# Four pieces of the down projection moved into the up phase of a ConvFFN

**Profiler page.** The page is one execution under the profiler, slowest core; times in us unless marked ns, Lnnn a source line. Parts: engine busy times, 40 slices in busy tenths (PEclk is TensorE's granted clock), DMA queues, the critical chain, the costliest instruction groups (busy, mean ns, idle before and its releaser), DMA issues.

```text
span 3458.7 us, 50513 instructions; the slowest of 8 cores (3432.8 to 3458.7 us)
## 1 busy us (share of the span) xinstructions
PE 2806.4 (81%) x14844; PEld 1336.8 (39%) x14844; DVE 2493.9 (72%) x3997; ACT 1705.2 (49%) x2583; POOL 1217.0 (35%) x937
## 2 busy tenths in 40 slices
PE   2658872998989899898786788468988989889886
PEld 1324461443434344343333446323433434334332
DVE  1547735878888897886756675378879888897773
ACT  2336513655546465554435663245655556555552
POOL 2447613134233333432235763123324232332312
PEclk9788855999999999999997997579999999999998
DMA  9896273667677576765723114624545556454542
GB/s 184 132 159 137 61 179 109 166 158 206 175 183 198 160 205 153 202 171 150 206 79 133 65 48 109 190 76 128 183 131 170 153 156 185 137 166 140 153 152 91
DMA packets 173642, 513.72 MB, mean 149 GB/s; under 512 B 18032, under 2 KB 45808, under 8 KB 170352
## 3 DMA queue, kind: packets, MB, share of 16 engines
q1 hardware_dynamic: 160736, 438.87, 41.7%
q0 software_dynamic: 12640, 71.62, 13.7%
HBM read 525.41 MB, written 91.37 MB: 178 GB/s over the span
## 4 chain that ended last, share of the span: by engine, by line
PE 43%; DVE 23%; issue 11%; DMA 8%; ACT 7%; POOL 5%; another core or an unknown queue 2%; SPq 1%; DVEq 0%; ACTq 0%; POOLq 0%
PE P L551 18%; PE P L581 9%; PE P L524 6%; DVE R L1111 5%; PE P L455 4%; DVE R L1114 3%; DMA R<-mod_c 3%; DVE R L940 2%; DVE R L862 2%; PE P L433 2%; DMA R<-up_b 1%; DVE R L1059 1%; DMA R<-taps_b 1%; ACT L625 1%
## 5 line engine op out<-in xcount | busy, mean ns | idle before, releaser
L551 PE MATMUL P<-R 128*128 128x512 bf16 x5632 | 1283.1, 382 | 128.9 <-DVE ZT L1118 95.0
L551 PEld LDWEIGHTS P<-R 128*128 128x128 bf16 x5632 | 541.2, 98 | 820.0 <-issue 205.9
L757 ACT ACTIVATE R<-P,PV 128x512 f32<-128x512 f32 x704 | 537.7, 775 | 487.2 <-PE P L551 465.7
L581 PE MATMUL P<-R 128*128 128x512 bf16 x2816 | 643.8, 391 | 35.5 <-DVE ZT L1118 19.1
L1111 DVE SCALAR_TENSOR_TENSOR R<-P,PV,R 128x511 f32<-128x511 f32 x704 | 523.5, 744 | 119.3 <-ACT R L757 113.8
L1114 DVE SCALAR_TENSOR_TENSOR R<-P,PV,R 128x510 f32<-128x510 f32 x704 | 527.1, 749 | 75.0 <-DVE R L1111 2.3
L581 PEld LDWEIGHTS P<-R 128*128 128x128 bf16 x2816 | 281.8, 100 | 392.4 <-issue 84.4
L1263 POOL TENSOR_TENSOR R<-X,R 128x512 f32<-128x512 f32 x128 | 168.2, 1318 | 515.9 <-DVE R L932 515.9
L1270 POOL TENSOR_TENSOR X<-X,R 128x512 f32<-128x512 f32 x128 | 167.0, 1308 | 432.0 <-DVE R L940 369.7
L1212 POOL TENSOR_TENSOR SQ<-SQ 128x512 f32<-128x512 f32 x144 | 185.7, 1290 | 326.8 <-ACT SQ L617 186.5
L617 ACT ACTIVATE SQ<-X 128x1024 f32<-128x1024 f32 x128 | 134.6, 1054 | 264.5 <-POOL X L1270 145.1
(11 more groups left out here) (141 smaller groups left out, 3227.6 us busy)
## 6 DMA issues: line engine op xcount, KB each, us to landing
R<-up_b SPq DMA_DIRECT2D x352, 512.0 KB, 4.1
R<-down_b SPq DMA_DIRECT2D x256, 352.0 KB, 3.0
X<-x_fm SPq DMA_DIRECT2D x64, 512.0 KB, 9.6
X<-xs_s SPq DMA_DIRECT2D x64, 512.0 KB, 5.7
up_b<-up_c POOLq DMA_DIRECT2D x22, 1024.0 KB, 13.7
xs_s<-R SPq DMA_DIRECT2D x32, 512.0 KB, 7.1
out_fm<-R SPq DMA_DIRECT2D x32, 512.0 KB, 5.5
R<-mod_c POOLq DMA_DIRECT2D x12, 1024.0 KB, 22.2
```

The source lines that it names most:

```text
L551: mm = pe.matmul(P[:, 2 * (j % 2) + g, :], lhsT=WU[s][:, kc, g * 128:(g + 1) * 128], rhs=HTF[:, kc, :], start=kc == 0, stop=kc == 7)
L581: mm = pe.matmul(P[:, 2 * pair + m % 2, :], lhsT=WD[s][:, kc, :], rhs=AT[:, 11 * half + kc, :], start=half == 0 and kc == 0, stop=half == ...
L757: act.activation(out=ACC[:, n % 3, g, :], in_=P[:, 2 * (j % 2) + g, :], func=AF.Identity, scale=PV[:, l, PV_FW + 88 + jj:PV_FW + 89 + jj], ...
```

**Starting point.**

- median of 3 runs: 3454.84 us (3450.87 to 3466.36)
- span of the profiled execution: 3458.7 us
- PE busy: 2806.4 us (81%)
- DVE busy: 2493.9 us (72%)
- ACT busy: 1705.2 us (49%)
- POOL busy: 1217.0 us (35%)
- L551 (up matmuls): 1283.1 us busy, 128.9 us idle before, 95.0 of it until DVE ZT L1118
- L581 (down matmuls): 643.8 us busy, 35.5 us idle before
- chain that ended last: PE 43%, DVE 23%, issue 11%, DMA 8%, ACT 7%, POOL 5%

**Reference program.**

```python
h = rms_norm(x, ffn_pre_g[l]) * (1.0 + sc2) + sh2
u = causal_depthwise_conv(h @ ffn_up[l], ffn_conv_w[l], ffn_conv_b[l])   # 3 taps
ug, uv = jnp.split(u, 2, axis=-1)
y = (jax.nn.gelu(ug) * uv) @ ffn_down[l]
x = x + g2 * rms_norm(y, ffn_post_g[l])
```

**Change tried.** Down weights come in pieces of 8, 8 and 6 k-chunks per output chunk (before: two of 11), in 4 slots (before: 3). Pieces (m, p) = (0,0), (1,0), (0,1), (1,1) run after up steps 14, 16, 19 and 20. Output chunks 0 and 1 use banks 4 and 5, chunks 2 to 7 banks 0 to 5. The modulation quarters move from banks 4/5 to the bank SF of the statistics, and from steps 1, 5, 9, 13, 17, 21 to 3, 6, 9, 13, 17, 21.

```diff
-RT, RU, RD = 3, 3, 3
+RT, RU, RD = 3, 3, 4
-MQJ = [1 + q * 20 // (MQ - 1) for q in range(MQ)]
+MQJ = [3, 6, 9, 13, 17, 21]
+KP = ((0, 8), (8, 16), (16, 22))
+DNSEQ = [(0, 0), (1, 0), (0, 1), (1, 1), (0, 2), (1, 2)] + [(m, p) for m in range(2, 8) for p in range(3)]
+ND = len(DNSEQ)
+DNPOS = {mp: n for n, mp in enumerate(DNSEQ)}
+EARLYJ = {14: 0, 16: 1, 19: 2, 20: 3}
+DNBANK = [4, 5, 0, 1, 2, 3, 4, 5]
...
-    WD = [R4b[:, 6144 + 1408 * s:6144 + 1408 * s + 1408].rearrange("p (k n) -> p k n", k=11) for s in range(RD)]
+    WD = [R4b[:, 6144 + 1024 * s:6144 + 1024 * s + 1024].rearrange("p (k n) -> p k n", k=8) for s in range(RD)]
...
+            def piece(i, m, p, k0=None, k1=None):
+                a, b = KP[p]
+                k0, k1 = (a, b) if k0 is None else (k0, k1)
+                s, n = wd_load(i, DNPOS[(m, p)])
+                pe.wait_ge(l_wd[s], n)
+                for kc in range(k0, k1):
+                    if m < 3:
+                        pe.wait_ge(v_at, NJ * i + kc + 1)
+                    mm = pe.matmul(P[:, DNBANK[m], :], lhsT=WD[s][:, kc - a, :], rhs=AT[:, kc, :], start=kc == 0, stop=kc == NJ - 1)
+                if k1 == b:
+                    mm.then_inc(p_dn, 1)
...
-                        pe.wait_ge(a_yf, 8 * (i - 1) + 2 * (2 + j) + 2)
+                        pe.wait_ge(a_yf, 8 * (i - 1) + 2 * j + 4)
...
                     if j == 0 and more:
+                        if t > 0:
+                            pe.wait_ge(a_yf, 8 * i)
                         transposed(i + 1, 0)
                         transposed(i + 1, 1)
...
-                                mod_quarter(t * MQ + q)
-                for m in range(8):
-                    pair = (NJ + m // 2) % 2
-                    if m < 4 and m % 2 == 0:
-                        pe.wait_ge(v_zt, NJ * i + NJ - 1 + m // 2)
-                    elif m % 2 == 0:
-                        pe.wait_ge(a_yf, 8 * i + m - 2)
-                    for half in range(2):
-                        s, n = wd_load(i, 2 * m + half)
-                        pe.wait_ge(l_wd[s], n)
-                        for kc in range(11):
-                            if m == 0:
-                                pe.wait_ge(v_at, NJ * i + 11 * half + kc + 1)
-                            mm = pe.matmul(P[:, 2 * pair + m % 2, :], lhsT=WD[s][:, kc, :], rhs=AT[:, 11 * half + kc, :],
-                                           start=half == 0 and kc == 0, stop=half == 1 and kc == 10)
-                        mm.then_inc(p_dn, 1)
-                    if m == 0:
-                        if more:
-                            stat("fpre", i + 1)
-                        elif l + 1 < L:
-                            stat("pre", i + 1)
+                                mod_quarter(l, t, t * MQ + q)
+                    if j in EARLYJ:
+                        if EARLYJ[j] == 0:
+                            for key in (("out", i + 1, 7), ("out", i + 1, 6)) if more else ():
+                                pe.wait_ge(*freed(key))
+                            if t > 0:
+                                pe.wait_ge(a_yf, 8 * i)
+                        piece(i, *DNSEQ[EARLYJ[j]])
+                piece(i, 0, 2, 16, 21)
+                piece(i, 1, 2, 16, 21)
+                pe.wait_ge(v_zt, NJ * i + NJ - 1)
+                piece(i, 2, 0, 0, 7)
+                piece(i, 0, 2, 21, 22)
+                piece(i, 1, 2, 21, 22)
+                piece(i, 2, 0, 7, 8)
+                if more:
+                    stat("fpre", i + 1)
+                elif l + 1 < L:
+                    stat("pre", i + 1)
+                for m, p in DNSEQ[DNPOS[(2, 1)]:]:
+                    if p == 0 and m == 4:
+                        pe.wait_ge(v_zt, NJ * i + NJ)
+                    if p == 0 and m in (6, 7):
+                        pe.wait_ge(a_yf, 8 * i + m - 5)
+                    piece(i, m, p)
```

More of the change, by code:

```diff
@@ L98, in ring_order @@
             n += 1
-        m = 0
         for t in range(-1, NT):
+            m = 0
             i = l * NT + t
@@ L107, in ring_order @@
                     keys.append(("out", i + 1, OUTJ.index(j)))
-                if l + 1 < L and t >= 0:
-                    keys += [("mq", t * MQ + q) for q in range(MQ) if MQJ[q] == j]
             for key in keys:
@@ L149, in build @@
     up_d = din("up_c", [L, NJ, 128, 8, 256])
-    dn_d = din("down_c", [L, 16, 128, 11, 128])
+    dn_d = din("down_c", [L, 8, 128, 22, 128])
     taps_d = din("taps", [L, NG, 96, 16])
@@ L164, in build @@
     up_b = dscr("up_b", [L, NJ, 128, 8, 256])
-    dn_b = dscr("down_b", [L, 16, 128, 11, 128])
+    dn_b = dscr("down_b", [L, 8, 128, 22, 128])
     taps_b = dscr("taps_b", [L, NG, 96, 16])
@@ L326, in build @@
     v_zt = sem("v_zt")
+    p_mq = sem("p_mq")
+    v_mq = sem("v_mq")
     v_at = sem("v_at")
@@ L373, in wu_load, with wd_load, dn_done @@
         return n % RU, 16 * (n // RU + 1)
-    def wd_load(i, m):
-        n = 16 * i + m
+    def wd_load(i, n):
+        n = ND * i + n
         return n % RD, 16 * (n // RD + 1)
+    def dn_done(i, m):
+        return p_dn, ND * i + DNPOS[(m, 2)] + 1
     with nc.Block() as block:
@@ L394, in stat @@
                     pe.wait_ge(a_ln, same[-1] + 1)
+                if kind == "fpost" and i < (L - 1) * NT:
+                    pe.wait_ge(v_mq, MQ * (i + 1))
                 b0, nb = SUM0[(kind, i)], SUMS[kind]
@@ L525, in out_proj, with mod_quarter @@
                 mm.then_inc(p_ring, 1)
-            def mod_quarter(q):
-                out = bank(("mq", q))
+            def mod_quarter(l, t, q):
+                if q > 0:
+                    pe.wait_ge(v_mq, q)
+                if q % MQ == 0:
+                    i = l * NT + t
+                    last = ("fpost", i - 1) if t > 0 else ("A", i + NT - 1)
+                    pe.wait_ge(a_ln, ST[last] + 1)
                 pe.wait_ge(d_msq, 16 * (q + 1))
                 for kc in range(8):
-                    mm = pe.matmul(out[:, 0:1], lhsT=MSQ[:, kc, :], rhs=SCb[:, kc:kc + 1], start=kc == 0, stop=kc == 7)
-                mm.then_inc(p_ring, 1)
+                    mm = pe.matmul(SF[:, 0:1], lhsT=MSQ[:, kc, :], rhs=SCb[:, kc:kc + 1], start=kc == 0, stop=kc == 7)
+                mm.then_inc(p_mq, 1)
+            def piece(i, m, p, k0=None, k1=None):
[9 more added lines that the diff above has]
+                    mm.then_inc(p_dn, 1)
             def ffn(l, t):
@@ L780, in ffn @@
                 for m in range(8):
-                    bank = P[:, 2 * ((NJ + m // 2) % 2) + m % 2, :]
-                    act.wait_ge(p_dn, 16 * i + 2 * m + 2)
+                    bank = P[:, DNBANK[m], :]
+                    act.wait_ge(*dn_done(i, m))
                     p = PAIR0[("fpost", i)] + m // 2
@@ L893, in gated @@
                 if l > 0 and i % NT == 0 and tb == 0:
-                    v.wait_ge(p_dn, 16 * i)
+                    v.wait_ge(p_dn, ND * i)
                 v.wait_ge(*freed(kg))
@@ L1134, in ffn @@
                             if MQJ[q] == j:
-                                key = ("mq", t * MQ + q)
                                 s = t * MQ + q
-                                v.wait_ge(*ready(key))
-                                v.tensor_tensor(out=MOD[:, l + 1, s:s + 1], in0=out_bank(key)[:, 0:1], in1=PV[:, l + 1, PV_MB + s:PV_MB + s + 1],
-                                                op=ALU.add).then_inc(fb[RING[key][0]], 1)
+                                v.wait_ge(p_mq, s + 1)
+                                v.tensor_tensor(out=MOD[:, l + 1, s:s + 1], in0=SF[:, 0:1], in1=PV[:, l + 1, PV_MB + s:PV_MB + s + 1],
+                                                op=ALU.add).then_inc(v_mq, 1)
                 if l + 1 < L and not more:
-                    v.wait_ge(*freed(("mq", 47)))
-                    v.wait_ge(*freed(("mq", 46)))
+                    v.wait_ge(v_mq, 48)
                     scale_vectors(l + 1, True, True)
@@ L1230, in stage_quarter @@
                 if q > 0:
-                    g.wait_ge(*ready(("mq", q - 1)))
+                    g.wait_ge(p_mq, q)
                 g.dma_start(out=MSQ, in_=mod_d[1, q // 4, :, q % 4]).then_inc(d_msq, 16)
@@ L1252, in cast_job @@
                         g.wait_ge(k_dn[b], 16 * l)
-                    g.dma_start(out=dn_b[l, 2 * b:2 * b + 2].rearrange("j p k n -> (j p) (k n)"),
-                                in_=dn_d[l, 2 * b:2 * b + 2].rearrange("j p k n -> (j p) (k n)")).then_inc(k_dn[b], 16)
+                    g.dma_start(out=dn_b[l, b], in_=dn_d[l, b]).then_inc(k_dn[b], 16)
             def cast_jobs(l, t, part, parts):
@@ L1322, in mixer_in @@
                     else:
-                        g.wait_ge(p_dn, 16 * NT * l)
+                        g.wait_ge(p_dn, ND * NT * l)
                     g.memset(R4[:, 0:5120], 0.0).then_inc(g_zero, 1)
@@ L1445, in load_up, with load_dn @@
                 sp.dma_start(out=WU[s], in_=up_b[l, j]).then_inc(l_wu[s], 16)
-            def load_dn(i, m):
+            def load_dn(i, n):
```

(19 more changed lines are left out.)

**Effect.** The edit cost 1.7% of the run time.

The changed kernel took 3515.38 us in the median of 5 runs; the kernel before, run beside it, 3466.36 us. The ratio is 1.0168, 95% interval [1.0138, 1.0199]: 1.7% slower, about 58 us. In some executions one die of the chip ran at a lower clock: the two medians count them, the ratios and the times given for the experiments leave them out.

The account below looks back on a forecast made before the run. In 12 of 16 tiles VectorE's chain from the last product was taken to bound the seam. 19 us lost there against 18 us gained in each layer's last two tiles came close to nothing: 3454 us, range 3420 to 3485.

Parts of the forecast that it names:

- Both places of the loss: Two small costs at the transposes: statistics moved about 0.9 us, matmuls slowed perhaps 0.7 us; 12 x 1.6 = 19 us lost.
- the saved TensorE time does not shorten 12 of the 16 tiles: Seam between tiles: VectorE's chain hangs on the last product, so the 4.8 us saved become idle time at the transposes.
- the order at the turn, "about 0.9 us": Down phase's start: bank 0 closes after 12 matmuls of other banks, moving statistics and VectorE's chain by about 0.9 us.
- the clock at the transposes, "perhaps 0.7 us": After TensorE's wait of 5 to 7 us ahead of the full first half, slower matmuls cost perhaps 0.7 us.
- what the last tiles give back, "18 us": Each layer's last two tiles, without that normalisation: tile 6 gives back 4.8 us, tile 7 about 4; 2 x 8.8 = 18.
- the pieces cost nothing in the up phases of the full tiles: Up steps 14 to 20: 32 of 176 down matmuls per tile, 6.9 us, fit TensorE's idle time; no cost expected.

**Why the prediction was wrong.**

The forecast was 3454 us, no change, range 3420 to 3485. Measured were 3515.38 us, ratio 1.0168. Both places of the loss were named, but its size was far too small, for the forecast left the clock out at the one place and took it too small at the other.

**The main cause.** The change moves matmuls of the down phase into gaps that TensorE has in the up phase, but what ends last between two tiles is VectorE's chain: last product, statistics, the next tile's input, the normalisation of a later convolution. The change created two idle stretches of TensorE. One stands at the turn from the up phase to the down phase, in all 16 tiles (0 to 15, eight per layer), ahead of the product of step 20, the last but one; the other ahead of the next tile's transposes, in 12 of 16 tiles. Behind both the granted clock was 0.50 (1.2 GHz), and 16 matmuls there took 5.4 to 5.6 us instead of 3.6, on the path of VectorE. A core spent 728.4 us at that clock, before the change 604.3. With only the order at the turn repaired the kernel took 3475.82 and 3485.53 us. With TensorE also kept busy ahead of the transposes, all four pieces still in the up phase, it took 3448.82 to 3460.21 us, ratio 0.9977 [0.9961, 0.9993]. With no piece in the up phase, but all else of the change, it was 1.0029 [1.0005, 1.0053].

**Right: the saved TensorE time does not shorten 12 of the 16 tiles.** The prediction said that the earlier end of the down phase becomes idle time at the transposes, since VectorE's normalisation ends when it ended before. At the last product 135 to 136 down matmuls were left and before the change 154 to 158 (forecast: 133 and 155), and TensorE's wait at the transposes rose from 0.66 to 6.59 us.

**Wrong in size: the order at the turn, "about 0.9 us".** This is the step that failed first. The forecast was that the first output chunk closes behind 12 matmuls of other banks, which moves the statistics and VectorE's chain by 0.9 us per tile. (It called the chunk's bank 0; it is bank 4, and with the chunk's own matmul on product 20 it is 13 matmuls that stand ahead of its last.) That was sized at full clock. But with the pieces done early TensorE has nothing left to do: at the end of tile 10 it stood still for 4.92 us ahead of the product of step 20, and the granted clock behind that wait was 0.50. So output chunk 0 was ready 3.6 us after the last product and not 0.7. Measured: from the last product to VectorE's first tap of the next tile 42.38 us instead of 39.44, 2.94 us per tile, 35 us in all, against 11 forecast. With TensorE kept busy in that wait, order unchanged, the stretch took 40.80 us, so at full clock the order costs 1.36 us, half a microsecond more than forecast, and the other 1.58 us are the clock, for which the forecast had no term here. In the second layer alone, where the useless matmuls fitted into the wait, the order made 1.35 us and the clock 1.87.

**Wrong in size: the clock at the transposes, "perhaps 0.7 us".** The forecast had read from the kernel before that matmuls took 624 ns, not 379, behind a wait of 4 us (3.94 us, for the weights of a modulation quarter, at the turn of a tile of the first layer), but took the low clock ahead of the full first half of an up phase for a part of a step only. Up step 1, the second of the 22 steps of an up phase, took 5.64 us instead of 3.62, on VectorE's path. With the turn repaired, filling the wait with useless matmuls took 1.92 us off each full up phase of the second layer and 1.50 off those of the first: 6 x 1.92 + 6 x 1.50 = 20.5 us, against 8 forecast. Moving the transposes behind step 1 instead did not help (1.0154 [1.0115, 1.0193]): three shorter waits lowered the clock too, to 0.58, and step 2, the third, took 5.73 us.

The Trainium skill, page "TensorE: Matmul & The Clock Gate", section "HAM oscillation — how this bites in real kernels", describes this pattern for waits for data: a wait that recurs in a loop throttles TensorE anew each time. The traces here agree for waits for another engine; the start of up step 1 had a granted clock of 1.00 before the change and of 0.50 with it.

**Wrong: what the last tiles give back, "18 us".** The forecast let the last two tiles of each layer, which have no normalisation behind them, gain 4.8 and about 4 us. Tiles 6 and 14, the last but one of each layer, gave back 3.27 us each between the last product and the next up phase. The last down phase and what follows it ended 1.7 us sooner after the last product, since it too began at a low clock (0.58 in its first 4 us); with the order at the turn repaired the clock was 1.00 there, and it ended 5.1 us sooner. Tile 15's up phase became 2.0 us longer (95.9 to 97.9 us): it has no work of the next tile's, and the pieces delay it, as forecast. Tile 7's became 2.9 us shorter (108.2 to 105.3 us), but that is not the pieces' doing: with no piece in it, and all else of the change, it was 103.2 us. With the 2.3 us between the layers the sum is 6.5 + 1.7 + 2.3 + 2.9 - 2.0 = 11.4 us, not 18.

**Right for the second layer: the pieces cost nothing in the up phases of the full tiles.** With the turn repaired and the wait ahead of the transposes filled, the up phases of tiles 9 to 14 took 105.76 us, before the change 106.01. In tiles 1 to 6 they took 110.79 us, and 110.45 without any piece, 0.34 less.

**Open.** In the first layer the up phases of tiles 1 to 6 were 3.16 us longer than before (109.10 to 112.26 us), in the second layer those of tiles 9 to 14 only 2.15. With no piece in them those of the first layer were still 1.35 us longer than before, so this part hangs on the smaller loads, the moved quarters or the other transfers of that layer; which, was not tried. TensorE's wait for the weights of the modulation quarters fell, from 44.0 to 22.3 us on core 0, so it is not that wait.

**What to carry to other kernels.**

Work that is pulled forward leaves a hole where it stood. Ask what the engine does in that hole, and put work that depends on nothing new into it, ahead of the first wait; the matmul that another engine waits for must come right behind its operand. And price a new idle stretch of TensorE twice: if it is off the critical path it costs nothing itself, but the matmuls behind it ran at half the clock here, and those may be on the path.

**What the runs showed that was not expected.**

Useless work made a kernel faster. The changed kernel with its order at the turn repaired took 3475.82 and 3485.53 us; 240 additional matmuls, 20 in each of 12 waits of about 5 us, took it to between 3448.82 and 3460.21 us. A low clock did not always follow one long wait: waits of 3.35, 0.61 and 1.97 us within 8 us, with a few short matmuls between them, left a granted clock of 0.58 in a following 4 us window, while a wait of 1.66 us ahead of the 20 useless matmuls left 1.00.
